# Key units that multiply both memory parts at once, and three expert loads moved to ScalarE's queue

## The chip, the cores and the metric

The kernel runs on one core of a Trainium2 chip. The metric is the device time of one execution in microseconds (us), lower is better. TensorE multiplies matrices into PSUM banks, VectorE and ScalarE do elementwise work, GpSimd builds masks, and SP (SyncE) issues most of the DMA transfers. ScalarE has a DMA queue of its own. All queues feed the same 16 DMA engines.

## The reference

One decoder layer for 256 prompt tokens and 8 sample tokens that share their weights (float32):

```
kv = rmsnorm(mem, g_mem) @ w_mkv              # 256 memory tokens -> keys (512), values (512)
z  = rmsnorm(x, g_mix) @ w_in                 # u, v, p, q and three gates of 2048
a  = gelu(u) * (tril(W_s) @ LayerNorm(gelu(v)) + b_s)
b  = multi-scale causal pooling of p, per-group linear map, scale
c  = attention of q (4 heads of 128) over the keys and values
h  = x + (sum_i sigmoid(gate_i) * (branch_i @ w_br_i)) @ w_o
y  = h + top-1 of 4 groups, then top-2 of its 8 SwiGLU experts (2048 -> 512 -> 2048)
out = rmsnorm(y, g_final)
```

All 32 experts are read in full: 403 of the 545 MB that the DMA engines move.

## The kernel before

**Dense part.** Each float32 operand is split into a high and a low part of type float32r, and a product is three matmuls: high by high, high weights by low data, low weights by high data. The weights come in units of 1 MB (128 output columns, 16 blocks `j` of 128 rows). For a unit ScalarE writes the high half (`w_hi`), VectorE the low half (`w_lo`), TensorE multiplies; two buffers `b` alternate. Units 0 to 3 make the keys from the memory (`mem_hi`, `mem_lo`, 256 tokens), units 4 to 7 the values. Units 0 and 1 are worked on side by side in four quarters of four blocks (`first_keys`), as weights and memory arrive with them; ScalarE and VectorE make their parts in the order `first_high(0)`, `mem_high`, `first_high(1)`, and likewise the low parts. `WARM` calls of TensorE on the identity run ahead of that.

**Expert part.** The 32 experts go in 8 rounds of 4. A round is 24 chunks of 2 MB: chunks 0 to 7 and 8 to 15 are gate and up, 16 to 23 down. Two neighbouring chunks are a pair `q` (4 MB), which has one of five places, `PAIR_SLOT`: two in `ring`, one in `trunk`, two in `side`. `QUADS` lists neighbouring pairs that come in one load of 8 MB: quad 0 (pairs 0 and 1, chunks 0 to 3) and quad 5 (pairs 5 and 6, chunks 10 to 13) use both places in `side`, quad 2 (pairs 2 and 3, chunks 4 to 7) both in `ring`. TensorE counts finished chunks in `e_used`. In a middle round (1 to 6) SP waits for a count and issues: quad 5 after chunk 3, pairs 7 to 10 after chunks 5, 7, 9 and 15, pair 11 after chunk 17, and for the next round quad 0 after chunk 17, pair 4 after chunk 19, quad 2 after chunk 23. Pairs 9 and 4 lie in `trunk`, pairs 7, 8, 10 and 11 in `ring`. ScalarE in a round: silu after chunk 7, and four times a copy of a down result into `y` (after chunks 17, 19, 21 and 23) with sums of squares between them.

The first and the last round are issued by SP in other orders, which the change leaves as they are.

Of the kernel before, what the change touches and what calls it, by code (L numbers as in the profile page):

```python
# [123 lines left out]
def branch_kernel(nc, io, outs):  # L124
# [5 lines left out]
    with ctx:  # L130
# [114 lines left out]
        xn_hi, br_hi, br_lo, xn_lo = [v.rearrange("p (j t) -> p j t", j=KT) for v in three]  # L245
        mem_hi = split_part("mem_hi", TRUNK0 + KT * T, KT * NM).rearrange("p (j t) -> p j t", j=KT)
        mem_lo = split_part("mem_lo", TRUNK0 + 2 * KT * T, KT * NM).rearrange("p (j t) -> p j t", j=KT)

# [164 lines left out]
        raw_full = [sem("raw0_full"), sem("raw1_full")]  # L413
        hi_done, lo_done, br_split, br_hi_done = sem("hi_done"), sem("lo_done"), sem("br_split"), sem("br_hi_done")
        sp_step, xcol_in = sem("sp_step"), sem("xcol_in")
        lg_exp_in, lg_exp = sem("lg_exp_in"), sem("lg_exp")
# [44 lines left out]
        def _(sp):  # L461
# [386 lines left out]
        def _(act):  # L848
# [41 lines left out]
            def take_key(n):  # L890
                nc.scalar.activation(kT[:, n, :], take_z(n)[:, 0:NM], ACT.Copy).then_inc(z_done, 1)

            def take_kv(n):
                next_hi(n)
                if n < NH:
                    take_key(n)
                else:
                    act.sem_inc(z_done, 1)

# [201 lines left out]
            npass = act.value_load(npass_i[0:1, 0:1], min_val=1, max_val=9)  # L1101
            with act.Fori(0, npass) as k:
                with act.Fori(0, ROUNDS) as r:
# [34 lines left out]
        def _(dve):  # L1138
# [68 lines left out]
            for q in range(QUARTER):  # L1207
# [4 lines left out]
                first_low(1, q)  # L1212
            for n in range(-6, -3):
                split_lo(n)
# [444 lines left out]
        def _(pe):  # L1659
# [36 lines left out]
            def blk(n):  # L1696

                three_products(z(Z_V + n), n % 2, xn_hi, xn_lo, 0, KT, lo_after(n),
                               in_parts(xn_ready, 4) if n == 0 else None).then_inc(z_ready, 1)

            def memory(n):

                three_products(z(n), n % 2, mem_hi, mem_lo, 0, KT, lo_after(n - N_MKV),
                               None).then_inc(z_ready, 1)

            def values(n):

                i0, hi, lo = 4 * (n - NH), wide_hi[n % 2], wide_lo[n % 2]
                for i in range(4):
                    j = i0 + i  # L1710
                    if j == 2:
# [3 lines left out]
                    if i % 2 == 0:  # L1715
                        pe.wait_ge(lo_done, lo_after(n - N_MKV)[1] + (i // 2 + 1 - PIECES))
                    for t in range(2):
                        ps, m = aux(A_VR + t), slice(t * P, (t + 1) * P)
                        mm(ps[:, :], mem_hi[:, j, m], hi[:, i, :], start=j == 0, stop=False)  # L1719
                        mm(ps[:, :], mem_lo[:, j, m], hi[:, i, :], start=False, stop=False)  # L1720
                        ins = mm(ps[:, :], mem_hi[:, j, m], lo[:, i, :], start=False, stop=j == KT - 1)
                ins.then_inc(z_ready, 1)
# [53 lines left out]

            def first_keys(q):

                for b in range(2):
                    pe.wait_ge(*((first_lo, 2 * q + b + 1) if q < 3 else (lo_done, PIECES * (b + 1))))  # L1780
                    for j in range(4 * q, 4 * q + 4):
                        if b == 0:
                            pe.wait_ge(mem_ready, j + 1)
                        mm(bank[b][:, 0:NM], w_hi[b][:, j, :], mem_hi[:, j, :], start=j == 0, stop=False)
                        mm(bank[b][:, 0:NM], w_hi[b][:, j, :], mem_lo[:, j, :], start=False, stop=False)
                        ins = mm(bank[b][:, 0:NM], w_lo[b][:, j, :], mem_hi[:, j, :], start=False, stop=j == KT - 1)
                    if q == 1 and b == 0:
                        ins.then_inc(first_used, 1)
                    if q == 3:
                        ins.then_inc(z_ready, 1)  # L1790
# [3 lines left out]
            for q in range(QUARTER):  # L1794
                first_keys(q)
            for n in range(2, NH):
# [552 lines left out]
```

## Time and profile before

| | |
|---|---|
| median of 3 runs | 1582.59 us (1581.85 to 1582.63) |
| profiled execution, its own time | 1582.27 us |
| its span, first to last instruction | 1580.5 us |
| mean granted TensorE clock | 0.925 |
| TensorE matmul busy | 1348.8 us (85%) |
| VectorE, ScalarE, GpSimd busy | 560.1, 410.8, 20.6 us |
| DMA | 544.68 MB, 345 GB/s over the span |

Times of rows are microseconds from the span's start. The name before the arrow is written, the names after it are read. PE is TensorE, PEld its weight loads, DVE VectorE, ACT ScalarE; SPq and ACTq are DMA issues of SP and ScalarE. A matmul's own duration is longer than its step, because matmuls overlap; a pace is read from starts.

### The profile page before, as it was taken

Reading aid. Unit: us, or ns where it says so; the run is one execution under the profiler, and the core shown is the slowest. Engines: PE = TensorE matmul, PEld = TensorE weight load, DVE = VectorE, ACT = ScalarE, POOL = GpSimd, SP = SyncE. Lnnn points to the kernel's source line nnn. Section 1 sums busy time; section 2 is a strip of 40 time slices with the busy share of each in tenths; the row PEclk is TensorE's granted clock in tenths of the full one; section 3 lists DMA queues with packets and bytes.
Section 4 is the critical chain, followed back from the end, with each engine's and each line's share of the span. In section 5 each row is a group of like instructions: output and inputs, shape, how many; then the busy total and the mean of one; then the engine's idle time right before and its main releaser. Section 6 shows DMA issues by size and latency. Waiting matters only on the chain.

```text
span 1580.5 us, 24074 instructions
## 1 busy us (share of the span) xinstructions
PE 1348.8 (85%) x9985; PEld 923.5 (58%) x9985; DVE 560.1 (35%) x900; ACT 410.8 (26%) x625; POOL 20.6 (1%) x54
## 2 busy tenths in 40 slices
PE   9999999999999999999778578578487498398497
PEld 8999999999999999963222232232232132132232
DVE  6657875554555555432112112112012021021024
ACT  7545353333333344322101101102002002002003
POOL 0100000000000000010000000000000000000000
PEclk9999999999999999999989879789789789699699
DMA  9777545545555669799999999999999999999997
GB/s 370 294 266 278 161 160 187 186 159 190 182 185 186 260 235 390 278 398 421 438 433 436 433 430 440 430 430 440 431 430 439 431 431 441 428 432 440 425 430 326
DMA packets 40696, 544.68 MB, mean 345 GB/s; under 512 B 5560, under 2 KB 7736, under 8 KB 13504
## 3 DMA queue, kind: packets, MB, share of 16 engines
q1 hardware_dynamic: 40360, 543.96, 84.0%
q8 instruction: 35, 0.57, 0.1%
q14 instruction: 13, 0.11, 0.0%
q10 hardware_dynamic: 288, 0.04, 0.0%
HBM read 540.30 MB, written 3.68 MB: 344 GB/s over the span
## 4 chain that ended last, share of the span: by engine, by line
PE 68%; DMA 30%; ACT 1%; DVE 1%; issue 0%; SPq 0%; DVEq 0%; ACTq 0%
DMA ring<-in_expert_chunks 26%; PE bank L1684 12%; PE bank L1685 12%; PE bank L1686 12%; PE bank L2167 12%; DMA side<-in_expert_chunks 5%; PE bank L2170 3%; PE bank L2024 3%; PE bank L2083 3%; PE bank L2075 1%; PE bank L2062 1%; PE bank L1956 1%; PE bank L1958 0%; PE bank L1957 0%; PE bank L1719 0%; PE bank L2069 0%
## 5 line engine op out<-in xcount | busy, mean ns | idle before, releaser
L1166 DVE TENSOR_TENSOR w_lo<-ring,w_hi 128x1024 fp32r<-128x1024 f32 x216 | 255.9, 1227 | 222.8 <-ACT w_hi L865 222.2
L1684 PE MATMUL bank<-xn_hi,w_hi 128*128 128x264 f32 x1120 | 318.8, 285 | 0.0
L1685 PE MATMUL bank<-xn_lo,w_hi 128*128 128x264 f32 x1120 | 317.3, 283 | 0.0
L1686 PE MATMUL bank<-xn_hi,w_lo 128*128 128x264 f32 x1120 | 317.1, 283 | 0.0
L865 ACT ACTIVATE w_hi<-ring 128x1024 fp32r<-128x1024 f32 x216 | 217.5, 1054 | 365.4 <-PE bank L1686 313.2
L1684 PEld LDWEIGHTS bank<-xn_hi,w_hi 128*128 128x128 f32 x1120 | 210.9, 188 | 1.1 <-issue 1.0
L1685 PEld LDWEIGHTS bank<-xn_lo,w_hi 128*128 128x128 f32 x1120 | 211.1, 188 | 0.1
L1686 PEld LDWEIGHTS bank<-xn_hi,w_lo 128*128 128x128 f32 x1120 | 210.0, 187 | 0.0
L2167 PE MATMUL bank<-side 128*32 128x512 f32 x1024 | 130.3, 645 | 82.7 <-DMA side<-in_expert_chunks 82.6
L2167 PE MATMUL bank<-ring,side 128*32 128x512 f32 x752 | 102.4, 667 | 94.2 <-DMA ring<-in_expert_chunks 94.2
L1582 DVE TENSOR_SCALAR side<-bank,small 128x128 f32<-128x128 f32 x56 | 19.7, 351 | 361.6 <-PE bank L2024 361.6
L2167 PEld LDWEIGHTS bank<-side 128*32 128x32 f32 x1024 | 30.9, 115 | 155.6 <-DMA side<-in_expert_chunks 88.2
L2024 PEld LDWEIGHTS bank<-trunk,x_all 128*128 128x128 f32 (+1 forms) x672 | 86.0, 205 | 56.0 <-issue 56.0
L2167 PEld LDWEIGHTS bank<-ring,side 128*32 128x32 f32 x752 | 20.9, 116 | 142.9 <-DMA ring<-in_expert_chunks 95.0
L1106 ACT ACTIVATE side<-bank,small 128x512 f32<-128x512 f32 x8 | 5.5, 688 | 377.7 <-PE bank L2167 377.7
L2170 PE MATMUL bank<-ring,side 128*32 128x512 f32 x704 | 88.9, 620 | 15.9 <-DMA ring<-in_expert_chunks 14.3
L1111 ACT ACTIVATE side<-bank 128x512 f32<-128x512 f32 x32 | 19.1, 598 | 301.9 <-PE bank L2170 284.6
L2024 PE MATMUL bank<-trunk,x_all 128*128 128x128 f32 (+1 forms) x672 | 96.5, 296 | 0.0
L1575 DVE TENSOR_TENSOR trunk<-trunk,bank 128x512 f32<-128x512 f32 x48 | 33.0, 688 | 147.7 <-PE bank L2083 147.7
L2083 PE MATMUL bank<-side 128*128 128x512 f32 x144 | 78.3, 673 | 6.5 <-ACT side L1111 6.5
L1684 PE MATMUL bank<-br_hi,w_hi 128*128 128x264 f32 x256 | 72.6, 284 | 0.0
L1685 PE MATMUL bank<-br_lo,w_hi 128*128 128x264 f32 x256 | 72.5, 283 | 0.0
(365 smaller groups left out, 1603.7 us busy)
## 6 DMA issues: line engine op xcount, KB each, us to landing
ring<-in_dense_units SPq DMA_DIRECT2D x108, 1024.0 KB, 4.8
ring<-in_expert_chunks SPq DMA_DIRECT2D x27, 4096.0 KB, 21.8
trunk<-in_expert_chunks SPq DMA_DIRECT2D x13, 4096.0 KB, 35.1
ring<-in_expert_chunks SPq DMA_DIRECT2D x14, 2048.0 KB, 11.9
side<-in_expert_chunks SPq DMA_DIRECT2D x4, 4096.0 KB, 30.4
side<-in_expert_chunks SPq DMA_DIRECT2D x5, 2048.0 KB, 11.1
trunk<-in_expert_chunks SPq DMA_DIRECT2D x5, 2048.0 KB, 15.9
ring<-in_expert_chunks SPq DMA_DIRECT2D x5, 1024.0 KB, 8.8
```

What stands on the lines that cost most here:

```text
L865: nc.scalar.activation(w_hi[b][:, js, :], raw[b][:, js, :], ACT.Copy).then_inc(hi_done, 1)
L1111: nc.scalar.activation(y[:, n % 2, :], bank[2 + n][:, :], ACT.Copy).then_inc(y_ready, 1)
L1166: V.tensor_tensor(w_lo[n % 2][:, js, :], raw[n % 2][:, js, :], w_hi[n % 2][:, js, :], ALU.subtract).then_inc(lo_done, 1)
L1575: V.tensor_tensor(xv, xv, like(t, bank[7 - (job + t) % 2][p0:p1, :]), ALU.add).then_inc(aux_done, 1)
L1582: V.tensor_scalar(xgT[:, 2 * q, :], bank[7][:, 0:P], gffnr[:, 2 * q:2 * q + 1], None, ALU.mult).then_inc(even_taken, 1)
L1684: mm(ps[:, 0:n], w_hi[b][:, j, :], x_hi[:, j, :], start=j == k0, stop=False)
L1685: mm(ps[:, 0:n], w_hi[b][:, j, :], x_lo[:, j, :], start=False, stop=False)
L1686: ins = mm(ps[:, 0:n], w_lo[b][:, j, :], x_hi[:, j, :], start=False, stop=j == k1 - 1)
L2024: ins = mm(bank[b][:, 0:P], xr[0:n, t, j, :], P01f[0:n, t, :], start=t == 0, stop=t == 2)
L2083: mm(ps[0:cnt, :], PwT[:, t0:t0 + cnt], y[:, n % 2, :], start=True, stop=True).then_inc(aux_ready, 1)
L2167: ins = mm(bank[c // 8][sl, :], xgT[:, j, sl], weights(c, jj, e, first), start=j == 0, stop=j == KT - 1)
L2170: ins = mm(bank[2 + n][sl, :], hT[:, j, sl], weights(c, jj, e, first), start=j == 0, stop=j == 3)
```

## The change

It has two parts.

*Key units.* `mem_hi` and `mem_lo` become the two halves of one tensor with a view that has both for a block `j` side by side, so that the high weights meet both in one matmul of 512 columns; the low weights still meet `mem_hi` alone. The two halves of the result stand in one bank (`KEY_BANK`, four banks for four units), ScalarE copies the first to `kT`, and VectorE adds the second (`add_key`). In units 0 and 1 the order of blocks and waits is rewritten, with waits for the single parts. A value unit runs its high products ahead of the low ones in each half, and the column spread for x moves from the third block to the second value unit. `WARM` goes from 11 to 9.

*Expert loads.* Quad 0, pair 4 and quad 2 of the next round are issued in ScalarE's loop, behind its copies of `y` number 0, 1 and 3, which wait for the same counts of `e_used`. ScalarE's loop body is written out for the first and the last round without loads.

```diff
-WARM = 11
+WARM = 9
+KEY_BANK = (0, 1, 4, 5)
...
+        mem_f = split_part("mem", TRUNK0 + KT * T, 2 * KT * T).rearrange("p (s n) -> p s n", s=2)
+        mem_both = mem_f[:, :, 0:KT * NM].rearrange("p s (j t) -> p j s t", t=NM)
+        mem_hi, mem_lo = mem_both[:, :, 0, :], mem_both[:, :, 1, :]
...
-                    quad_after(0, 17, at, bass.ds(r + 1, 1))
-                    pair_after(4, 19, at, bass.ds(r + 1, 1))
-                    quad_after(2, 23, at, bass.ds(r + 1, 1))
...
+            def next_quad(q, r):
+
+                act.sem_inc(second_in[q], 16)
+                act.sem_inc(second_in[q + 1], 16)
+                act.sem_inc(full[PAIR_SLOT[q + 1]], 16)
+                src = expert_chunks.rearrange("r c p n -> r (c p n)")[:, QUADS[q] * P * CHUNK:(QUADS[q] + 4) * P * CHUNK]
+                act.dma_start(quad[q].rearrange("p (o n) -> p o n", o=1),
+                              src.rearrange("r (p m) -> p r m", p=P)[:, bass.ds(r + 1, 1), :]).then_inc(full[PAIR_SLOT[q]], 16)
...
                         nc.scalar.activation(y[:, n % 2, :], bank[2 + n][:, :], ACT.Copy).then_inc(y_ready, 1)
+                        if loads and n == 0:
+                            next_quad(0, r)
+                        if loads and n == 1:
+                            next_pair(4, r)
+                        if loads and n == 3:
+                            next_quad(2, r)
...
+            with act.Fori(0, npass) as k:
+                finished_blocks(k, 0, False)
+                with act.Fori(1, ROUNDS - 1) as r:
+                    finished_blocks(k, r, True)
+                finished_blocks(k, ROUNDS - 1, False)
...
+            def add_key(n):
+
+                dve.wait_ge(key_half, n + 1)
+                V.tensor_tensor(kT[:, n, :], kT[:, n, :], bank[KEY_BANK[n]][:, NM:2 * NM], ALU.add).then_inc(z_done, 1)
+
+            split_lo(-6)
+            split_lo(-5)
+            add_key(0)
+            add_key(1)
+            split_lo(-4)
+            add_key(2)
             dve.wait_ge(x_sqrt, 1)
             root_diag(rx, 2, 5)
             split_lo(-3)
+            add_key(3)
...
+            def key_high(b, n, j, start=False):
+
+                mm(bank[KEY_BANK[n]].rearrange("p (s t) -> p s t", s=2), w_hi[b][:, j, :], mem_both[:, j, :, :], start=start, stop=False)
+
+            def key_low(b, n, j, stop=False):
+
+                return mm(bank[KEY_BANK[n]][:, 0:NM], w_lo[b][:, j, :], mem_hi[:, j, :], start=False, stop=stop)
...
+                j0 = 4 * q
+                first_ready(q, 0, True)
+                for j in range(j0, j0 + 4):
+                    pe.wait_ge(mem_hi_done, j + 1)
+                    key_low(0, 0, j)
+                for j in range(j0, j0 + 3):
+                    high(0, j)
+                first_ready(q, 1, False)
+                for j in range(j0, j0 + 3):
+                    high(1, j)
```

TensorE in the second quarter of units 0 and 1 (and likewise in the third and fourth). Before, the quarter of one unit goes block by block through its three products, which are 12 instructions; the rows show the first blocks of it:

```order
L1784 MATMUL bank<-mem_hi,w_hi_49 128x256
L1785 MATMUL bank<-mem_lo,w_hi_49 128x256
L1786 MATMUL bank<-mem_hi,w_lo_51 128x256
L1784 MATMUL bank<-mem_hi,w_hi_49 128x256
L1785 MATMUL bank<-mem_lo,w_hi_49 128x256
L1786 MATMUL bank<-mem_hi,w_lo_51 128x256
```

And the same quarter of both units after the change, complete (`w_lo_51` and `w_hi_49` are unit 0's low and high weights, `w_lo_52` and `w_hi_50` unit 1's):

```order
L1745 MATMUL bank<-mem,w_lo_51 128x256 x4
L1741 MATMUL bank<-mem,w_hi_49 128x512 x3
L1741 MATMUL bank<-mem,w_hi_50 128x512 x3
L1886 MATMUL bank<-mem,w_hi_49 128x512
L1741 MATMUL bank<-mem,w_hi_50 128x512
L1745 MATMUL bank<-mem,w_lo_52 128x256 x4
```

24 instructions of 256 columns have become 8 of 256 and 8 of 512; unit 0's low products stand first, unit 1's last.

SP at the end of a middle round before: pair 11, then quad 0, pair 4 and quad 2, each behind a wait (ISA rows are waits and semaphore writes, the register rows compute the count), and the loop's branch:

```order
L594 DMA ring<-in_expert_chunks 128x8192
L667 ISA
L667 DMA side<-in_expert_chunks 128x16384
L658 REGISTER_ALU
L601 ISA
L601 DMA trunk<-in_expert_chunks 128x8192
L663 REGISTER_ALU
L667 ISA
L667 DMA ring<-in_expert_chunks 128x16384
L703 REGISTER_ALU
L703 COMPARE_AND_BRANCH
```

After the change SP branches right behind pair 11, so that quad 5 of the next round is what it waits for next. Pair 4 stands on ScalarE between its second copy of `y` (L1127) and the sums of squares (L1143):

```order
L1127 ACTIVATE side<-bank 128x512
L1117 ISA
L1117 DMA trunk<-in_expert_chunks 128x8192
L1141 REGISTER_ALU
L1143 ACTIVATE side,small<-trunk 128x512
```

Quad 0 and quad 2 stand likewise behind the first and the fourth copy. The loads, their sizes and the buffers are the same; the queue is another.

## Rows read from the trace of the kernel before

**Rows 1.** The page: busy tenths of the DMA engines in 40 slices of the span.
```profile
DMA  9777545545555669799999999999999999999997
```

**Rows 2.** By stage: us; PE, PEld, DVE, ACT, POOL busy; clock; DMA share; GB/s.
```profile
0.80:1.80 1.00, 0.21 (x1) 0.21 (x2) 0.27 (x8) 0.53 (x1) 0.76 (x4) 1.00 0.00 0
...
800.00:1000.00 200.00, 149.48 (x938) 53.56 (x930) 33.96 (x64) 24.72 (x52) 0.00 (x0) 0.86 1.01 435
```

**Rows 3.** Waits of TensorE from 7 to 690 us: total, times, longest.
```profile
PE bank L1784 <- DVE mem_lo L1173: 0.3, 1, 0.3
```

**Rows 4.** Timeline of SP's issues: start, us, instruction.
```profile
966.52 0.33 SPq L594 DMA_DIRECT2D ring<-in_expert_chunks  x1
967.25 0.33 SPq L667 DMA_DIRECT2D side<-in_expert_chunks  x1
977.61 0.33 SPq L601 DMA_DIRECT2D trunk<-in_expert_chunks  x1
993.25 0.33 SPq L667 DMA_DIRECT2D ring<-in_expert_chunks  x1
```

**Rows 5.** DMA issues from 960 to 1010 us: KB, us to landing.
```profile
ring<-in_expert_chunks SPq DMA_DIRECT2D x1, 4096.0 KB, 20.7
trunk<-in_expert_chunks SPq DMA_DIRECT2D x1, 4096.0 KB, 38.6
side<-in_expert_chunks SPq DMA_DIRECT2D x1, 39.3
ring<-in_expert_chunks SPq DMA_DIRECT2D x1, 42.3
```

**Rows 6.** Timeline of TensorE at the round's end: start, us, instruction.
```profile
989.20 2.78 PE L2170 MATMUL bank<-ring,side 128*32 128x512 f32 x24
991.80 1.05 PE L2158 MATMUL bank<-ring,side 128*32 128x256 f32 x16
...
1006.60 3.64 PE L2167 MATMUL bank<-side 128*32 128x512 f32 x16 [12.71 <-DMA side<-in_expert_chunks]
```

**Rows 7.** Timeline of TensorE in the key and value units.
```profile
11.04 0.28 PE L1785 MATMUL bank<-mem_lo,w_hi 128*128 128x256 f32 x1
...
16.20 0.28 PE L1786 MATMUL bank<-mem_hi,w_lo 128*128 128x256 f32 x1
...
19.12 0.39 PE L1684 MATMUL bank<-mem_hi,w_hi 128*128 128x256 f32 x1
...
35.13 0.40 PE L1719 MATMUL bank<-w_hi,mem_hi 128*128 128x512 f32 x1
...
44.66 0.39 PE L1719 MATMUL bank<-w_hi,mem_hi 128*128 128x512 f32 x1
```

**Rows 8.** Timeline of VectorE there; in brackets the idle time before.
```profile
15.21 1.67 DVE L1173 SCALAR_TENSOR_TENSOR mem_lo<-ring,small,mem_hi 128x256 fp32r<-128x256 f32 x4
16.79 0.68 DVE L1205 TENSOR_TENSOR w_lo<-ring,w_hi 128x512 fp32r<-128x512 f32 x1
...
28.57 2.36 DVE L1166 TENSOR_TENSOR w_lo<-ring,w_hi 128x1024 fp32r<-128x1024 f32 x2 [3.14 <-ACT w_hi L865]
32.01 0.18 DVE L1178 RECIPROCAL small<-small 128x3 f32<-128x3 f32 x1 [1.08 <-ACT small L930]
...
36.29 3.29 DVE L1187 SCALAR_TENSOR_TENSOR x_all<-x_all,small,bank 128x264 f32<-128x264 f32 x8 [0.70 <-DMA x_all<-in_x_cols]
```

**Rows 9.** Timeline of ScalarE: its second DMA issue, and a copy of y.
```profile
31.69 0.34 ACTq L931 DMA_DIRECT2D side<-in_gain_cols  x1
...
966.19 0.60 ACT L1111 ACTIVATE side<-bank 128x512 f32<-128x512 f32 x1 [30.52 <-PE bank L2170]
```

**Rows 10.** DMA queues (q1 SP's, q10 ScalarE's): packets, MB, share; 3:3.5, then 33:35.
```profile
q1 hardware_dynamic: 42, 0.17, 94.7%
q10 hardware_dynamic: 43, 0.01, 9.5%
...
q1 hardware_dynamic: 71, 0.74, 86.8%
```

More of the change, by code:

```diff
@@ L890, in take_key @@
             def take_key(n):
[L891 removed]
+                act.wait_ge(z_ready, n + 1)
+                nc.scalar.activation(kT[:, n, :], bank[KEY_BANK[n]][:, 0:NM], ACT.Copy).then_inc(key_half, 1)
             def take_kv(n):
@@ L897, in take_kv @@
                 else:
+                    act.wait_ge(z_done, n)
                     act.sem_inc(z_done, 1)
@@ L1101, in _, with next_pair, finished_blocks @@
             npass = act.value_load(npass_i[0:1, 0:1], min_val=1, max_val=9)
-            with act.Fori(0, npass) as k:
-                with act.Fori(0, ROUNDS) as r:
+            def next_quad(q, r):
[5 more added lines that the diff above has]
+                              src.rearrange("r (p m) -> p r m", p=P)[:, bass.ds(r + 1, 1), :]).then_inc(full[PAIR_SLOT[q]], 16)
+            def next_pair(q, r):
+                s = PAIR_SLOT[q]
+                act.sem_inc(second_in[q], 16)
+                act.dma_start(pair[s].rearrange("p (o n) -> p o n", o=1), pair_v[:, q, bass.ds(r + 1, 1), :]).then_inc(full[s], 16)
+            def finished_blocks(k, r, loads):
                     it = k * ROUNDS + r
@@ L1212, in _ @@
                 first_low(1, q)
-            for n in range(-6, -3):
-                split_lo(n)
+            def add_key(n):
[7 more added lines that the diff above has]
+            add_key(2)
             dve.wait_ge(x_sqrt, 1)
@@ L1714, in values @@
                         spread(A_R, ((2, 0, P), (3, P, P), (4, TP, TS)))
[L1715 to L1721, printed above, removed]
+                    pe.wait_ge(hi_done, PIECES * n + p + 1)
+                    for i in (2 * p, 2 * p + 1):
+                        for t in range(2):
+                            ps, m = aux(A_VR + t), slice(t * P, (t + 1) * P)
+                            mm(ps[:, :], mem_hi[:, i0 + i, m], hi[:, i, :], start=i0 + i == 0, stop=False)
+                            mm(ps[:, :], mem_lo[:, i0 + i, m], hi[:, i, :], start=False, stop=False)
+                    pe.wait_ge(lo_done, PIECES * n + p + 1)
+                    for i in (2 * p, 2 * p + 1):
+                        for t in range(2):
+                            ps, m = aux(A_VR + t), slice(t * P, (t + 1) * P)
+                            ins = mm(ps[:, :], mem_hi[:, i0 + i, m], lo[:, i, :], start=False, stop=i0 + i == KT - 1)
                 ins.then_inc(z_ready, 1)
@@ L1775, in sample_values, with first_ready @@
                 return ins
-            def first_keys(q):
-                for b in range(2):
+            def first_ready(q, b, lo):
+                if lo:
                     pe.wait_ge(*((first_lo, 2 * q + b + 1) if q < 3 else (lo_done, PIECES * (b + 1))))
[L1781 to L1790, printed above, removed]
+                else:
+                    pe.wait_ge(*((first_hi, 2 * q + b + 1) if q < 3 else (hi_done, PIECES * (b + 1))))
@@ new lines, in first_high, with first_quarter @@
+            def first_high(b, j, s):
+                mm(bank[b][:, s * NM:(s + 1) * NM], w_hi[b][:, j, :], mem_both[:, j, s, :], start=j + s == 0, stop=False)
+            def first_quarter():
+                first_ready(0, 0, False)
+                for j in range(4):
+                    pe.wait_ge(mem_hi_done, j + 1)
+                    first_high(0, j, 0)
+                    if j == 0:
+                        first_ready(0, 0, True)
+                    key_low(0, 0, j)
+                    if j:
+                        pe.wait_ge(mem_ready, j)
+                        first_high(0, j - 1, 1)
+                first_ready(0, 1, False)
+                for j in range(4):
+                    first_high(1, j, 0)
+                    if j < 3:
+                        first_high(1, j, 1)
+                pe.wait_ge(mem_ready, 4)
+                first_high(0, 3, 1)
+                first_high(1, 3, 1)
+                first_ready(0, 1, True)
+                for j in range(4):
+                    key_low(1, 1, j)
@@ new lines, in later_quarter, with high @@
+            def later_quarter(q):
+                def high(b, j):
+                    pe.wait_ge(mem_ready, j + 1)
+                    key_high(b, b, j)
+                j0 = 4 * q
+                first_ready(q, 0, True)
+                for j in range(j0, j0 + 4):
+                    pe.wait_ge(mem_hi_done, j + 1)
+                    key_low(0, 0, j)
+                for j in range(j0, j0 + 3):
[3 more added lines that the diff above has]
+                    high(1, j)
+                pe.wait_ge(mem_ready, j0 + 4)
+                ins = mm(bank[0].rearrange("p (s t) -> p s t", s=2), w_hi[0][:, j0 + 3, :], mem_both[:, j0 + 3, :, :],
+                         start=False, stop=q == 3)
+                if q == 1:
+                    ins.then_inc(first_used, 1)
+                if q == 3:
+                    ins.then_inc(z_ready, 1)
+                high(1, j0 + 3)
+                first_ready(q, 1, True)
+                for j in range(j0, j0 + 4):
+                    ins = key_low(1, 1, j, j == KT - 1)
+                if q == 3:
+                    ins.then_inc(z_ready, 1)
@@ L1792, in _ @@
             for _ in range(WARM):
                 mm(bank[7][:, 0:P], ident[:, :], ident[:, :], start=True, stop=True)
-            for q in range(QUARTER):
-                first_keys(q)
+            first_quarter()
+            for q in range(1, QUARTER):
+                later_quarter(q)
             for n in range(2, NH):
```

20 lines of the change are left out of this document (13 added, 7 removed).

## The prediction

> **What bounds the kernel now.** I read the page first, then busy time by stage, then the two places that the diff touches. On the page the DMA engines are busy in every slice from some 690 us on, and not before [rows 1]. The stage table puts the DMA share from 800 to 1000 us at 1.01, at 435 GB/s, with TensorE busy in 149 of 200 us [rows 2]. Before that it is the other way: TensorE's waits between 7 and 690 us come to 0.3 us in all [rows 3]. So the dense part is bound by TensorE, the expert part by bytes, and the two edits lie one in each.
>
> How the byte bound works in a middle round: SP issues seven loads, of which the last four matter here [rows 4]. Issue plus time to landing [rows 5] gives pair 11, the round's last, at 966.52 + 20.7 = 987.2, quad 0 at 967.25 + 39.3 = 1006.6, pair 4 at 977.61 + 38.6 = 1016.2 and quad 2 at 993.25 + 42.3 = 1035.6. The steps are 19.35 us for a quad of 8 MB and 9.65 us for a pair of 4 MB, with nothing between them. Back from pair 11 by one step, pair 10 landed at 977.5. A round of twelve pairs takes 12 x 9.67 = 116.0 us. TensorE waits 12.7 us for quad 0 [rows 6]; that costs nothing, since the engines move bytes meanwhile. What would cost is a time in which no load can be issued because its buffer isn't free. Now each load is issued with much still queued: quad 2 at 993.25, when pair 4 is to land only 23 us later.
>
> **Part 1: the key units.** The high weights of a key unit now meet both memory parts in one instruction of 512 columns. At 256 columns 43 steps go from 11.04 to 16.20 us, 0.120 us each; at 512 columns 42 steps go from 35.13 to 44.66 us, 0.227 us each [rows 7]. A pair of instructions saves 2 x 0.120 - 0.227 = 0.013 us. 56 of the 64 pairs are joined (not the first quarter's 8): 24 in units 0 and 1, 32 in units 2 and 3, which give 0.42 us.
>
> The first two units are bound by what ScalarE and VectorE deliver as well. TensorE starts sooner in the new order, on high parts, but the last low weights of unit 1 are ready only at 16.79 + 0.68 = 17.47 us [rows 8]. Before, its last 12 matmuls follow that, and unit 2 starts at 19.12 [rows 7]. In the new order the last memory part comes at 15.21 + 1.67 = 16.88; I take it that TensorE is done with the rest of unit 0 by then. It runs 3 joined steps, 2 joined steps and 4 low ones: 16.9 + 5 x 0.227 + 4 x 0.120 = 18.5. The gain there is 0.6, at most 19.12 - 17.47 - 0.48 = 1.2, at least nothing. Sum: 0.6 + 0.42 = **1.0 us earlier**, bounds 0.4 to 1.6.
>
> What is added hides. VectorE gets four additions of 256 columns from PSUM; the nearest row is 3.29 us for 8 of 264 columns, 0.41 each. Two stand in an idle time of 3.14 us before the split at 28.57, one in that of 1.08 before 32.01, the last before 36.29, where VectorE waits 0.70 us for a load [rows 8]. That last gap has 0.3 us to spare; without any of this cover 4 x 0.41 = 1.6 us would go. The column spread moves behind value unit 4, 12 instructions later (2.7 us): it lands near 36, still before 36.29. The warm-up loses two calls, and real work begins where they end, so I take nothing for it. If the clock rose later, eight matmuls at half the pace would cost 8 x 0.120 = 1 us. With no wait up to 690 us, the 1.0 us carries into the expert part, whose first loads TensorE's progress releases.
>
> **Part 2: the three loads.** ScalarE waits for the same counts of `e_used` as SP did, after its copy of y, which began at 966.19 and took 0.60 [rows 9]. So quad 0 is issued near 967.1, as before, and quad 2 some 0.6 us behind its count. An issue takes ScalarE 0.34 us [rows 9], and it is mostly idle. What changes is the order of service: the rest of pair 10 and pair 11 in SP's queue, quad 0 and pair 4 in ScalarE's, share the same engines.
>
> How two queues share can be read where ScalarE's queue had work before [rows 10]: from 3 to 3.5 us 42 packets of SP's queue were moved and 43 of ScalarE's, though SP's were some twenty times as long. So they alternate packet for packet, whatever the size. A packet is one partition's line, 32 KB in a pair and 64 KB in a quad, 8 lines per engine and load, so 1.21 and 2.42 us. ScalarE's turns in quad 0 are then twice as long as SP's.
>
> The first such round by hand. The program's first issues, at 0.8 us, had moved nothing by 1.80 [rows 2], so an issue needs over 1 us to its first byte, and I take 1.7; the sharing starts at 968.8. Pair 10 has 7 lines left then (977.5 - 968.8 = 8.7 us), pair 11 has 8; ScalarE has 8 long lines and then 8 short ones. Strictly one by one, pair 10 lands at 968.8 + 7 x 3.63 = 994.2, quad 0 at 997.8, pair 11 at 997.8 + 7 x 2.42 = 1014.7; pair 4 lands at 1016.2 as before, since the same bytes are moved without a gap. Quad 2 needs the ring buffers of pair 10 and pair 11. After pair 11 lands TensorE needs 991.80 + 1.05 - 989.20 = 3.65 us for what is left of the round, and 1.8 more after a long wait (16 matmuls take 3.64 us at 1006.60, against 2.78 for 24 [rows 6]); ScalarE takes 0.6 for y, the issue 1.7. That is **7.7 us** from pair 11's landing to quad 2's first byte, and the other buffers are full. Pair 11 leads pair 4 by only 1.5 us, so the engines idle some 6.2 us.
>
> The other bound: ScalarE's second load was issued at 31.69 [rows 9], and from 33 to 35 us 71 packets were moved, all SP's [rows 10], 4 to 5 on each engine. With four lines of pair 10 let through first, pair 10 lands at 984.5, quad 0 at 1002.7 and pair 11 at 1009.9: the lead is 6.3, the idle time 1.4 us. I take **4.0 us a round**, near the middle, as no row has lines of this size in two queues. Six middle rounds (1 to 6) give 24 us. It is not won back, since the bytes that follow are the same.
>
> A rule of the Trainium skill bears on this. "DMA: Bandwidth & Descriptors", section "Queues, rings and completion order": a DMA engine goes round the queues that have work, but drains a whole packet, typically 9 to 17 descriptors, before it switches. That it goes round agrees with 42 against 43. That it drains so many descriptors would make a load's 8 lines one turn; the sum would then be 1581.3 in place of 1605.3.
>
> **Sum.** Against the profiled execution (1582.27, span 1580.5; the median of the runs is 1582.59): 1582.3 - 1.0 + 24 = **1605.3 us**.
>
> **Rivals.**
> 1. *Not slower: load by load.* If the engines switch only after a whole load, or keep a load's lines of the older queue ahead, pair 10 lands at 977.5, quad 0 at 996.9, pair 11 at 1006.5: its lead is 9.7 us. Idle time begins where the lead falls under 7.7. Then only part 1 is left, 1581.3. For it: the 71 packets without one of ScalarE's. Against it: 42 beside 43 in half a microsecond.
> 2. *Equal bytes.* If long lines are cut finer, each queue gets half: pair 10 lands 2 x 8.7 us after 968.8, at 986.2, and pair 11 19.3 later, at 1005.5. The lead is 10.7, no idle time, 1581.3 too. Against it: equal counts of unequal packets.
> 3. *Slower still.* If quad 2 is so late in the following rounds that it shares the engines with quad 5 of SP's queue, the waits add up and a round loses more than 6.3 us: 1582.3 - 1.0 + 6 x 6.3 = 1619 and more.
> 4. *Faster.* Part 1's bound of 1.6 us alone gives 1580.7. A real gain needs more than 435 GB/s from two queues, or a longer gain at the start; for neither do I see a row.
>
> **How the numbers follow.** 0.2% is 3.2 us, about what a measurement of this kernel can tell from no change. Forecast 0.58 (own range 1590 to 1618: 6 x 1.4 and 6 x 6.2 us), rivals 1 and 2 together 0.26, rival 3 0.08, rival 4 0.08. So slower 0.66, same 0.26, faster 0.08. The range must reach to rivals 1 and 2; it leaves out most of 3 and 4: 1580 to 1618.
>
> **What would show it.** Right: in a middle round the DMA share drops for 2 to 6 us after pair 4's landing; TensorE's wait for quad 0 is gone and there are waits of over 7 us for pair 10 and pair 11; the period is 117 to 122 us; quad 2 is issued more than 26 us after quad 0 (993.25 - 967.25). Unit 2 begins near 18.5 us. Wrong: a period of 116 us with the share at 1.00, which would mean that pair 11 kept its lead; or an opening that is no shorter.

## The result, and the profile after

| | before | after |
|---|---|---|
| median of 5 runs, in turn on one chip | 1581.95 us (1581.61 to 1582.63) | 1613.17 us (1612.20 to 1614.36) |
| ratio, 95% interval | | 1.0195 [1.0183, 1.0207] |
| profiled span | 1580.5 us | 1610.5 us |
| mean granted TensorE clock | 0.925 | 0.923 |
| TensorE matmul busy | 1348.8 us | 1345.5 us |

The change costs 31.2 us; 1605.3 was forecast, with 1590 to 1618 as the forecast's own range. TensorE has 3 us less work and ends 30 us later, so the loss is waiting.

The timeline of TensorE in the changed kernel: start, us, instruction, and in brackets the wait before it. The first three rows are the opening (units 0, 2 and the first value unit). The others are waits at the end of a middle round (pair 10, pair 11) and at the start of the next (quad 2): all three for the first, two for the second, quad 2 alone for the third and for the sixth (round 7's).

```profile
6.04 0.55 PE L1843 MATMUL bank<-mem,w_hi 128*128 128x256 f32 x1 [0.23 <-ACT mem L883]
...
18.48 2.00 PE L1741 MATMUL bank<-mem,w_hi 128*128 128x512 f32 x8
...
29.65 0.40 PE L1772 MATMUL bank<-w_hi,mem 128*128 128x512 f32 x1
...
874.78 1.94 PE L2278 MATMUL bank<-ring,side 128*32 128x512 f32 x8 [14.57 <-DMA ring<-in_expert_chunks]
...
896.58 5.35 PE L2278 MATMUL bank<-ring,side 128*32 128x512 f32 x24 [8.50 <-DMA ring<-in_expert_chunks]
...
930.05 3.22 PE L2275 MATMUL bank<-ring,side 128*32 128x512 f32 x16 [12.57 <-DMA ring<-in_expert_chunks]
...
995.33 1.93 PE L2278 MATMUL bank<-ring,side 128*32 128x512 f32 x8 [13.79 <-DMA ring<-in_expert_chunks]
...
1018.35 4.30 PE L2278 MATMUL bank<-ring,side 128*32 128x512 f32 x24 [8.73 <-DMA ring<-in_expert_chunks]
...
1170.12 3.64 PE L2275 MATMUL bank<-ring,side 128*32 128x512 f32 x16 [12.57 <-DMA ring<-in_expert_chunks]
...
1531.03 3.64 PE L2275 MATMUL bank<-ring,side 128*32 128x512 f32 x16 [14.99 <-DMA ring<-in_expert_chunks]
```

Unit 2 begins at 18.48 in place of 19.12 [rows 7], and the first value unit, 30.73 before, at 29.65. In a middle round the wait for quad 0 [rows 6] is gone; TensorE waits for pair 10 (874.78), pair 11 (896.58) and quad 2 (930.05).

The timeline of the issues in the changed kernel: SP's pair 11 in four of the six middle rounds, then ScalarE's quad 0, pair 4 and quad 2 in the first and quad 0 and quad 2 in the second.

```profile
849.06 0.33 SPq L597 DMA_DIRECT2D ring<-in_expert_chunks  x1
...
973.59 0.33 SPq L597 DMA_DIRECT2D ring<-in_expert_chunks  x1
...
1095.28 0.33 SPq L597 DMA_DIRECT2D ring<-in_expert_chunks  x1
...
1453.65 0.33 SPq L597 DMA_DIRECT2D ring<-in_expert_chunks  x1
...
849.13 0.36 ACTq L1110 DMA_DIRECT2D side<-in_expert_chunks  x1
860.59 0.35 ACTq L1117 DMA_DIRECT2D trunk<-in_expert_chunks  x1
903.40 0.34 ACTq L1110 DMA_DIRECT2D ring<-in_expert_chunks  x1
973.64 0.35 ACTq L1110 DMA_DIRECT2D side<-in_expert_chunks  x1
1024.02 0.34 ACTq L1110 DMA_DIRECT2D ring<-in_expert_chunks  x1
```

The same points in the kernel before: pair 11's issues (with that at 966.52 in [rows 4]), and quad 2's first matmuls of round 7.

```profile
850.44 0.33 SPq L594 DMA_DIRECT2D ring<-in_expert_chunks  x1
...
1082.55 0.33 SPq L594 DMA_DIRECT2D ring<-in_expert_chunks  x1
...
1430.70 0.33 SPq L594 DMA_DIRECT2D ring<-in_expert_chunks  x1
...
1499.73 3.64 PE L2167 MATMUL bank<-ring,side 128*32 128x512 f32 x16 [13.51 <-DMA ring<-in_expert_chunks]
```

Subtracting row from row dates the loss. The changed kernel is 1.4 us ahead at the first pair 11, then 7.1, 12.7 and, at the last, 22.95 us behind, and 31.3 us behind at quad 2 of round 7. So the first round costs 8.5 us, the second 5.7, the next three 3.4 each (10.2 over three), and 8.35 go between the last pair 11 and quad 2 of round 7. From there TensorE runs to the end with hardly a wait: 1610.5 - 1531.0 = 79.5 us after, 80.8 before.

DMA queues of the changed kernel from 978 to 988 us, with the loads of both queues open (packets, MB, share of 16 engines):

```profile
q10 hardware_dynamic: 40, 2.62, 60.5%
q1 hardware_dynamic: 41, 1.34, 31.1%
```

40 lines of 64 KB against 41 of 32 KB: the engines take one line from each queue in turn, and the quad gets twice the bytes. Then comes the idle time. The stretches around it in two rounds (us; PE, PEld, DVE, ACT, POOL busy; clock; DMA share; GB/s):

```profile
890.00:895.00 5.00, 0.00 (x0) 0.00 (x0) 0.00 (x0) 0.00 (x0) 0.00 (x0) 0.68 1.05 452
895.00:900.00 5.00, 3.42 (x18) 0.80 (x21) 0.00 (x0) 0.00 (x0) 0.00 (x0) 0.50 0.41 174
900.00:905.00 5.00, 5.00 (x42) 1.50 (x38) 0.00 (x0) 1.41 (x2) 0.00 (x0) 0.80 0.62 210
905.00:910.00 5.00, 5.00 (x44) 2.73 (x37) 0.70 (x2) 0.47 (x1) 0.00 (x0) 1.00 0.76 328
...
1020.00:1025.00 5.00, 5.00 (x46) 1.47 (x42) 0.00 (x0) 0.82 (x2) 0.00 (x0) 0.85 0.27 105
```

In the first round the shares miss 5 x (0.59 + 0.38 + 0.24) = 6.05 us, in the second 5 x 0.73 = 3.65 us. Pair 11 has just landed, pair 4 follows, and quad 2's buffers are still in use.

The engines' share over whole rounds, from one issue of pair 11 to the next, tells the same. The first row is the first middle round of the kernel before, the others are the first three of the changed kernel:

```profile
850.44:966.52 116.08, 84.75 (x539) 32.04 (x539) 18.75 (x37) 12.36 (x27) 0.00 (x0) 0.84 1.00 433
...
849.06:973.59 124.53, 84.35 (x539) 30.59 (x539) 18.74 (x37) 12.34 (x27) 0.00 (x0) 0.84 0.95 407
973.59:1095.28 121.69, 83.99 (x547) 31.29 (x547) 18.75 (x37) 12.33 (x27) 0.00 (x0) 0.85 0.97 418
1095.28:1214.72 119.44, 82.52 (x547) 30.77 (x539) 18.73 (x37) 12.33 (x27) 0.00 (x0) 0.86 0.98 421
```

Against 433 GB/s the first round lacks 124.53 x (433 - 407) / 433 = 7.5 us of bytes, the second 4.2 and the third 3.3. The rest of the 8.5 and the 5.7 us is not idle time: 50.7 and 50.9 MB move in these two stretches, where a round has 50.3, so that less is left to move at the next issue of pair 11.

### The profile page after: what moved, and what is told of

Same layout as the page of the kernel before. It is cut to its first block, busy times and chain, and to the rows that moved or that the text cites. A ratio compares the mean times of both kernels' runs of the same rounds, so it can differ in the third digit from the quotient of the medians.

```text
span 1610.5 us, 23944 instructions
## 1 busy us (share of the span) xinstructions
PE 1345.5 (84%) x9925; PEld 915.8 (57%) x9925; DVE 561.2 (35%) x904; ACT 410.2 (25%) x625; POOL 19.6 (1%) x54
## 4 chain that ended last, share of the span: by engine, by line
PE 65%; DMA 31%; DVE 1%; issue 1%; ACT 1%; DVEq 0%; ACTq 0%; SPq 0%
DMA ring<-in_expert_chunks 31%; PE bank L1722 11%; PE bank L1723 11%; PE bank L1724 11%; PE bank L2275 11%; PE bank L2278 5%; PE bank L2132 3%; PE bank L2183 2%; PE bank L2191 1%; PE bank L2170 1%; PE bank L2124 1%; PE bank L1741 1%; DMA ring<-in_dense_units 1%; PE bank L1745 1%; PE bank L2064 1%
## 5 line engine op out<-in xcount | busy, mean ns | idle before, releaser
L2278 PE MATMUL bank<-ring,side 128*32 128x512 f32 x704 | 102.0, 701 | 140.0 <-DMA ring<-in_expert_chunks 134.6
L2275 PE MATMUL bank<-ring,side 128*32 128x512 f32 x752 | 102.0, 665 | 91.2 <-DMA ring<-in_expert_chunks 91.2
L2278 PEld LDWEIGHTS bank<-ring,side 128*32 128x32 f32 x704 | 20.1, 121 | 206.0 <-DMA ring<-in_expert_chunks 143.6
L2275 PE MATMUL bank<-side 128*32 128x512 f32 x1024 | 121.0, 607 | 6.7 <-DMA side<-in_expert_chunks 6.6
L1127 ACT ACTIVATE side<-bank 128x512 f32<-128x512 f32 x32 | 19.1, 597 | 366.3 <-PE bank L2278 277.6
L2275 PEld LDWEIGHTS bank<-ring,side 128*32 128x32 f32 x752 | 20.9, 116 | 139.9 <-DMA ring<-in_expert_chunks 91.4
```

The source lines that it names most:

```text
L2275: ins = mm(bank[c // 8][sl, :], xgT[:, j, sl], weights(c, jj, e, first), start=j == 0, stop=j == KT - 1)
L2278: ins = mm(bank[2 + n][sl, :], hT[:, j, sl], weights(c, jj, e, first), start=j == 0, stop=j == 3)
```

## The experiments

Ratios are against the kernel before on the same chip. The first two undo one part each, one adds warm-up calls, three move one load alone, and the others change how the queues meet.

**Which part.** The key units alone (in the changed kernel the three loads go back to SP):

```diff
                     last_pair_load(bass.ds(r, 1))
+                    quad_after(0, 17, at, bass.ds(r + 1, 1))
+                    pair_after(4, 19, at, bass.ds(r + 1, 1))
+                    quad_after(2, 23, at, bass.ds(r + 1, 1))
...
-                        if loads and n == 0:
-                            next_quad(0, r)
...
```

> The key units as changed, the three loads back on SP's queue. If the two parts are independent, the opening keeps what the changed kernel shows there (unit 2 begins at 18.48 us in place of 19.12, the value units about 1.1 us earlier) and the middle rounds go back to 116.06 us: about 1581.0 us, ratio 0.9993, with TensorE's wait for quad 0 near 12.7 us again. If the opening's gain is lost before the expert part (absorbed by a DMA that doesn't move with it), 1582.0, ratio 1.0000. Rival: part of the 31 us lies in the key units; then clearly over 1583.

Measured: 1581.66 us, ratio 0.9995 [0.9986, 1.0004]. Unit 2 begins at 18.63 us; at quad 2 of round 7 nothing of the gain is left (timeline of TensorE of this kernel, against 1499.73 before):

```profile
1499.91 3.64 PE L2252 MATMUL bank<-ring,side 128*32 128x512 f32 x16 [13.82 <-DMA ring<-in_expert_chunks]
```

The loss isn't in the key units. Whether the whole kernel gains the 0.5 us is below what this comparison can tell.

The loads alone (in the kernel before, the changes of the second part as in the diff ahead):

> The kernel before with only the three loads moved to ScalarE's queue. Parts independent: 1613.2 + 1.0 = 1614.2 us, ratio 1.0204, middle rounds of 119.4 us after a first of 124.5 and a second of 121.7. Rival, the parts work against each other (the shorter opening makes the first sharing worse): clearly less than 1612.

Measured: 1612.25 us, ratio 1.0188 [1.0172, 1.0203], 0.9 us less than the changed kernel and not the 1.0 more that was expected; the run-to-run spread of both (1610.8 to 1613.8, 1612.2 to 1614.4) is larger than either. The three loads carry the loss.

The key units with two warm-up calls more, in one run:

```diff
-WARM = 9
+WARM = 11
```

> The key units alone with eleven warm-up calls in place of nine. If the two calls fewer cost nothing, the first real matmul begins when its data is there, 6.2 us or a little later, and unit 2 at 18.5 to 18.7 us as with nine. Rival, the slow steps of the first real matmuls (0.18 to 0.34 us in place of 0.12) delay the key units: with eleven unit 2 begins earlier, by up to 0.5 us.

Measured: 1581.72 us in one run, unit 2 at 18.50 us: the two calls make no difference that this run shows.

**One load alone.** From the changed kernel, two of the three loads go back to SP behind pair 11, in their old order; here for quad 0 alone:

```diff
                     last_pair_load(bass.ds(r, 1))
+                    pair_after(4, 19, at, bass.ds(r + 1, 1))
+                    quad_after(2, 23, at, bass.ds(r + 1, 1))
...
-                        if loads and n == 1:
-                            next_pair(4, r)
-                        if loads and n == 3:
-                            next_quad(2, r)
```

> The changed kernel with quad 0 alone on ScalarE's queue; pair 4 and quad 2 back on SP's, behind pair 11. By line-by-line turns, in the times of the kernel before: pair 10 lands at 994.2 and quad 0 at 997.8 as predicted, but then nothing is left in ScalarE's queue, and pair 11's 7 last lines go one behind the other: 997.8 + 7 x 1.21 = 1006.3, 9.9 us ahead of pair 4 (1016.2), more than the 7.7 us that quad 2 needs: no idle time, 1581 us, ratio 0.9993; at most 1 to 2 us a round if TensorE's backlog behind pair 10 delays it, 1592. Rival, each load on ScalarE costs its share of 32 us: about 1592 and no less.

> The changed kernel with pair 4 alone on ScalarE's queue; quad 0 and quad 2 back on SP's, behind pair 11. By line-by-line turns: pair 4, issued at 977.6, overtakes quad 0 and takes turns with pair 11's 6.5 last lines, which lands at 979.3 + 6.5 x 2.42 = 995; quad 0 comes last, at 1016. Quad 2 is issued near 1001, 15 us before that: no idle time, 1581 us, ratio 0.9993, and TensorE's wait for quad 0 grows from 12.7 to about 20 us. Rival, each load costs its share: about 1592.

> The changed kernel with quad 2 alone on ScalarE's queue. By line-by-line turns quad 2, issued at 993.25, takes turns with quad 0's last 4.8 lines, so quad 0 lands near 994.9 + 4.8 x 4.84 = 1018 in place of 1006.6; quad 5 can be issued 13.5 us behind that, 1032, its first byte 1.7 us later, 1033.7, just before the queues are empty at 1035.6: no idle time or very little, 1581 to 1585 us, ratio 0.9993 to 1.002. Rival, each load costs its share: about 1592.

Measured: quad 0 alone 1582.67 us, 1.0013 [1.0000, 1.0027]; pair 4 alone 1583.00, 1.0004 [0.9995, 1.0014]; quad 2 alone 1582.11, 1.0000 [0.9990, 1.0010]. None costs a share of 32 us. The order of landings did change, where line-by-line turns put them. TensorE with quad 0 alone (first matmuls on pair 10, then pair 11):

```profile
991.19 1.93 PE L2276 MATMUL bank<-ring,side 128*32 128x512 f32 x8 [16.22 <-DMA ring<-in_expert_chunks]
...
1005.71 2.78 PE L2276 MATMUL bank<-ring,side 128*32 128x512 f32 x24 [0.98 <-DMA ring<-in_expert_chunks]
```

With pair 4 alone (pair 11, then quad 0):

```profile
994.35 4.95 PE L2276 MATMUL bank<-ring,side 128*32 128x512 f32 x24 [5.26 <-DMA ring<-in_expert_chunks]
1016.09 3.47 PE L2273 MATMUL bank<-side 128*32 128x512 f32 x16 [14.89 <-DMA side<-in_expert_chunks]
```

With quad 2 alone (quad 0):

```profile
1015.44 3.64 PE L2273 MATMUL bank<-side 128*32 128x512 f32 x16 [22.43 <-DMA side<-in_expert_chunks]
```

Expected were 994.2 and 1006.3, 995 and 1016, and 1018; the waits grow to 16 and 22 us and cost nothing, because the engines move other bytes meanwhile (with pair 4 alone, at 434 GB/s from 990 to 1020 us). Only the wait for quad 0 in the second of them was off (14.9 against 20: pair 11 stalls TensorE first).

**Quad 0 and pair 4 together**, quad 2 on SP:

```diff
                     last_pair_load(bass.ds(r, 1))
+                    quad_after(2, 23, at, bass.ds(r + 1, 1))
...
-                        if loads and n == 3:
-                            next_quad(2, r)
```

> The changed kernel with quad 0 and pair 4 on ScalarE's queue and quad 2 back on SP's. If pair 11 is late because both stand beside it, this alone gives the whole loss: 1613 us, ratio 1.0195, rounds of 119.4 us with an idle time of 3 to 4 us before quad 2. Rival, quad 2's place on ScalarE's queue costs as well (it stands beside quad 5 or comes behind the last copy of y): 2 us a round less loss, about 1600. Rival, each load costs its share: about 1602.

Measured: 1624.57 us, 1.0268 [1.0251, 1.0285], more than with all three. Two loads that are free one by one cost 42 us as a pair: both stand beside pairs 10 and 11, and only then, by the prediction's reckoning, does pair 11 lose its lead over pair 4. The stretches around quad 2's issue (1028.40) show the idle time of 5 x (0.30 + 0.38 + 0.33) = 5.05 us in a second round, against 3.65 above:

```profile
1020.00:1025.00 5.00, 2.96 (x16) 0.80 (x20) 0.00 (x0) 0.00 (x0) 0.00 (x0) 0.50 0.70 301
1025.00:1030.00 5.00, 5.00 (x42) 1.43 (x38) 0.00 (x0) 1.86 (x2) 0.00 (x0) 0.83 0.62 210
1030.00:1035.00 5.00, 5.00 (x43) 2.66 (x36) 0.70 (x2) 0.02 (x1) 0.00 (x0) 1.00 0.67 288
```

That quad 2's own place on ScalarE's queue costs is refuted; there it even spares some. Why is only argued: with quad 2 on SP, pair 10 is used 24.5 us after quad 0's issue in this round (975.75 to 1000.24), against 21.7 (973.64 to 995.33), so more of the older queue was still to come when the turns began.

**The order kept on ScalarE's queue, in part.** Pair 11 is issued there too, ahead of quad 0:

```diff
-                    sp.wait_ge(e_used, at + (FREED_BY[PAIRS - 1] + 1))
-                    last_pair_load(bass.ds(r, 1))
...
                         if loads and n == 0:
+                            this_last(r)
                             next_quad(0, r)
```

> The changed kernel, with pair 11 issued by ScalarE as well, right ahead of quad 0, so that it stands ahead of quad 0 and pair 4 in the same queue; only pair 10 is left in SP's queue then. If pair 11 is late because loads of another queue overtake it: pair 10 shares with pair 11 line by line (7 lines of 32 KB against 8), lands at 968.8 + 2 x 8.7 = 986.2 in the times of the kernel before, pair 11 at 987.2 as before, quad 2 is issued some 15 us before pair 4 has landed, no idle time: 1581 us, ratio 0.9993, rounds of 116.1 us. Rival, it is the issuing on ScalarE (late, or between its own work): one load more there, so 1613 or more. Rival, two queues together deliver fewer bytes: still some pair 10 shared, a loss of 0 to 5 us a round, 1585 to 1613.

Measured: 1608.59 us, 1.0175 [1.0161, 1.0189]; 1581 was expected. No wait for pair 11 is left in this round, but the loss has moved: quad 2, issued at 999.07, is now waited for 25 us. TensorE at quad 2 in two rounds:

```profile
1168.17 3.64 PE L2282 MATMUL bank<-ring,side 128*32 128x512 f32 x16 [25.14 <-DMA ring<-in_expert_chunks]
1287.47 3.64 PE L2282 MATMUL bank<-ring,side 128*32 128x512 f32 x16 [25.07 <-DMA ring<-in_expert_chunks]
```

The queues from 1025 to 1045 us:

```profile
q1 hardware_dynamic: 64, 4.19, 48.4%
q10 hardware_dynamic: 64, 4.19, 48.4%
```

I had left out that SP's quad 5 then meets quad 2 in ScalarE's queue (issued at 1022.77): it takes half of the engines, is needed later, and once both are there nothing is queued behind them. In this round quad 2's first matmul is at 1049.21, and some 6 us later the share falls (us; PE, PEld, DVE, ACT, POOL busy; clock; DMA share; GB/s):

```profile
1055.00:1060.00 5.00, 5.00 (x45) 2.23 (x38) 0.78 (x3) 0.00 (x0) 0.00 (x0) 1.00 0.56 184
```

The two rows of TensorE are 119.30 us apart, 3.3 more than before. Both queues together move 8.38 MB in 20 us, 419 GB/s against 435 [rows 2], so two queues give no more bandwidth than one.

**Lines of 32 KB.** Quad 0 and quad 2 on ScalarE as two loads each; TensorE waits for both halves:

```diff
-                act.dma_start(quad[q].rearrange("p (o n) -> p o n", o=1),
-                              src.rearrange("r (p m) -> p r m", p=P)[:, bass.ds(r + 1, 1), :]).then_inc(full[PAIR_SLOT[q]], 16)
+                rows = src.rearrange("r (p m) -> p r m", p=P)
+                for half, done in enumerate((full[PAIR_SLOT[q]], second_in[q])):
+                    m = slice(half * 2 * CHUNK, (half + 1) * 2 * CHUNK)
+                    act.dma_start(quad[q].rearrange("p (o n) -> p o n", o=1)[:, :, m],
+                                  rows[:, bass.ds(r + 1, 1), m]).then_inc(done, 16)
```

> The changed kernel with quad 0 and quad 2 each issued by ScalarE as two loads of 4 MB, one behind the other, so that a line is 32 KB instead of 64 KB; TensorE still waits for the whole quad. If queues take turns line by line, each queue gets half the bytes: pair 10 lands at 968.8 + 2 x 8.7 = 986.2 in the times of the kernel before, pair 11 at 1005.1 to 1005.5, 10.7 us ahead of pair 4 (1016.2), against 7.7 us from its landing to quad 2's first byte: no idle time at first, 1581 us, ratio 0.999; if the lag builds up over rounds, up to 1 us a round, 1587. If the queues share by bytes already, or the loss comes from ScalarE's issuing, nothing changes: 1613.

Measured: 1648.58 us, 1.0410 [1.0393, 1.0426], the slowest of all and against both expectations. The place is again quad 2 beside quad 5, whose lines have stayed at 64 KB. TensorE at quad 2 in two rounds (126.16 us apart):

```profile
1187.37 3.64 PE L2279 MATMUL bank<-ring,side 128*32 128x512 f32 x16 [33.21 <-DMA ring<-in_expert_chunks]
1313.53 3.64 PE L2279 MATMUL bank<-ring,side 128*32 128x512 f32 x16 [34.81 <-DMA ring<-in_expert_chunks]
```

The queues from 1030 to 1050 us:

```profile
q1 hardware_dynamic: 95, 6.23, 71.8%
q10 hardware_dynamic: 96, 2.62, 30.4%
```

Equal turns (80 lines of 32 KB and 16 packets of under 512 bytes against 95 lines of 64 KB), and now SP's long lines take 6.23 MB where the quad that TensorE waits for gets 2.62. Once quad 2 is there the engines stand still (in this round its first matmul is at 1060.94):

```profile
1060.00:1065.00 5.00, 4.06 (x18) 1.19 (x19) 0.00 (x0) 0.00 (x0) 0.00 (x0) 0.50 0.00 0
```

To see whether it is the line, quad 5 gets short lines as well:

```diff
-                    quad_after(5, 3, at, bass.ds(r, 1))
+                    sp.wait_ge(e_used, at + 4)
...
+                    for half, done in enumerate((full[PAIR_SLOT[5]], second_in[5])):
+                        m = slice(half * 2 * CHUNK, (half + 1) * 2 * CHUNK)
+                        sp.dma_start(quad[5].rearrange("p (o n) -> p o n", o=1)[:, :, m],
+                                     quad_rows(QUADS[5])[:, bass.ds(r, 1), m]).then_inc(done, 16)
```

> The kernel with short lines for quad 0 and quad 2 (1648.6 us, where TensorE waits up to 34.8 us for quad 2), with SP's quad 5 also issued as two loads with lines of 32 KB. If the queues take turns line by line, quad 2's 32 KB lines got only a third of the engines beside quad 5's 64 KB lines; with equal lines they get half: the wait for quad 2 falls to near the 25.4 us of the run with pair 11 on ScalarE, where both had 64 KB lines, and the loss per round from 10.2 to 2 to 4 us: 1600 to 1612 us. If the queues share by bytes, nothing changes: 1648.

Measured: 1614.57 us, 1.0207 [1.0191, 1.0222], 2.6 us over the expected range. The later middle rounds do as expected (TensorE at quad 2, 118.86 us apart, 2.8 over 116.05):

```profile
1168.06 3.64 PE L2285 MATMUL bank<-ring,side 128*32 128x512 f32 x16 [25.93 <-DMA ring<-in_expert_chunks]
1286.92 3.64 PE L2285 MATMUL bank<-ring,side 128*32 128x512 f32 x16 [25.96 <-DMA ring<-in_expert_chunks]
```

What is over comes at both ends: the first two of these stretches from quad 2 to quad 2 take 122.28 and 118.40 us, and the last, to round 7, 127.01. There the wait for quad 2 is 35.3 us; it meets SP's loads of the last round, which this edit doesn't touch.

**One queue.** All seven loads of a middle round on ScalarE, in SP's old order, between its own work:

```diff
-                with sp.Fori(1, ROUNDS - 1) as r:
...
             def finished_blocks(k, r, loads):
                     it = k * ROUNDS + r
+                    if loads:
+                        act.wait_ge(e_used, it * CPR + (CREDIT + 4))
+                        this_quad(5, r)
+                        act.wait_ge(e_used, it * CPR + (CREDIT + 6))
+                        this_pair(7, r)
...
+                    if loads:
+                        for q in (8, 9, 10):
+                            act.wait_ge(e_used, it * CPR + (CREDIT + 1 + FREED_BY[q]))
+                            this_pair(q, r)
...
                         if loads and n == 0:
+                            this_pair(11, r)
                             next_quad(0, r)
```

> All seven loads of a middle round on ScalarE's queue, in the order in which SP issued them before; SP issues only what comes ahead of round 1's quad 5 and round 7's own loads. If the loss is a matter of two queues (later loads taking turns with earlier ones), it is gone: rounds of 116.1 us, each load landing as in the kernel before, 1581 us plus two places where the queues still meet, quad 5 of round 1 beside SP's pairs 2 and 3, and quad 2 of round 7 beside SP's pairs of that round, up to 5 us each: 1581 to 1591 us. Rival, issuing on ScalarE costs in itself, now with seven loads in place of three: 1613 or more.

Measured: 1592.44 us, 1.0070 [1.0056, 1.0084], 1.4 us over the expected range, and far from 1613. TensorE at quad 2 in rounds 2, 6 and 7:

```profile
921.03 3.64 PE L2297 MATMUL bank<-ring,side 128*32 128x512 f32 x16 [13.88 <-DMA ring<-in_expert_chunks]
...
1385.20 3.64 PE L2297 MATMUL bank<-ring,side 128*32 128x512 f32 x16 [13.88 <-DMA ring<-in_expert_chunks]
...
1510.88 3.64 PE L2297 MATMUL bank<-ring,side 128*32 128x512 f32 x16 [23.49 <-DMA ring<-in_expert_chunks]
```

Four rounds take (1385.20 - 921.03) / 4 = 116.04 us each: no loss at all with seven issues on ScalarE. Nearly all of the 10 us comes where the queues still meet: from quad 2 of round 6 to that of round 7 it is 125.68 us, 9.6 more than a round. There, from 1485 to 1505 us, each queue moved 86 lines, ScalarE's of 64 KB and SP's of 32 KB.

## Why the prediction was right, and where it was off

**Part 1, right in the trace, not seen in the time.** Unit 2 was put at 18.5 us; it begins at 18.48 in the changed kernel, and between 18.36 and 18.78 in every kernel that has the new units. The value units begin 1.1 us earlier (0.9 with the key units alone), where 1.0 was predicted. The path to 18.5 was a little other than forecast: VectorE's last memory part is there at 14.99 + 1.67 = 16.66 us and holds nothing up, since TensorE has been running its last eight joined steps from 16.15 on (TensorE of the changed kernel):

```profile
16.15 1.55 PE L1741 MATMUL bank<-mem,w_hi 128*128 128x512 f32 x6
```

So that the number fits so well is in part luck. The sentence that failed is that the 1.0 us carries into the expert part and so to the end: with the key units alone quad 2 of round 7 begins at 1499.91 against 1499.73, and the ratio's interval holds 1. In that kernel the first expert loads are issued from 687.84 us (688.20 before) and quad 5 of round 1 at 780.46 (780.39 before), but in the changed kernel, whose dense part is the same, at 687.45 and 779.22. One trace of each doesn't settle where the gain goes.

**Part 2, the mechanism as forecast.** Turns line by line, pairs 10 and 11 late by the overtaking loads, quad 2 issued 54 and 50 us after quad 0 (over 26 was asked), the share down behind pair 4, the wait for quad 0 gone: all there. Only the first period is outside of the 117 to 122 us that were named: the periods are 124.5, 121.7 and then 119.4 to 119.5. The experiments tell it apart from its rivals. It isn't the issuing on ScalarE, since seven loads there run rounds of 116.04 us. Rival 1 (load by load) and rival 2 (equal bytes) fall with 40 against 41 lines and with 95 against 96 at 6.23 and 2.62 MB, and with the wait for quad 2, which goes from 34 to 26 us when the other queue's lines are halved. By the rule of the Trainium skill ("DMA: Bandwidth & Descriptors", section "Queues, rings and completion order"), that a whole packet of typically 9 to 17 descriptors is drained before the switch, a quad's 8 lines, taken as 8 descriptors, would have been one turn and the time 1581.3; the counts show turns of one line, and the measurement decides.

**The step that was mis-sized** is "I take **4.0 us a round**, near the middle", times six: "Six middle rounds (1 to 6) give 24 us". Measured: 8.5, 5.7, 3.4, 3.4, 3.4 and 8.35 us, 32.7 in all. That 4.0 lies close to the 3.4 of the later rounds is luck, since it is the middle of two bounds for the first. Three things are in the difference.
- The strict bound was the right one for the first round. In the times of the kernel before (pair 11 issued at 849.06 for 966.52: add 117.46) pair 10 is used at 992.2 and pair 11 at 1014.0; one-by-one turns gave 994.2 and 1014.7, four lines let through first 984.5 and 1009.9. The row of the 71 packets, on which the lenient bound stood, had no loads of this size. The idle time then was 6.05 us against 6.2. Of the other 2.4 us by which pair 11's next issue is late, 1.4 are idle time elsewhere in the round (7.5 us in all) and 1.0 is the time of the bytes that were moved beyond a round's. By the rows of TensorE it is quad 2 that passes the delay on: beside quad 5's lines it takes 930.05 - 903.40 = 26.7 us from its issue to its first matmul, where it takes 21.8 in the kernel with quad 2 on SP's queue, ahead of quad 5.
- The price isn't the same in each round. From quad 0's issue to pair 10's first matmul it is 25.65 us in the first round, 21.69 in the second, where the idle time is 3.65 us, and 18.2 in the third; from there on a round costs 3.4. That less of the older queue is left when the turns begin, because more than a round's bytes were moved in each of the first two, fits this, and was not tried by itself.
- The end has a term of its own, which stood only in rival 3 (quad 2 sharing the engines with SP's next loads). The 8.35 us are no whole round: they lie between pair 11's issue and quad 2. The same stretch takes 1170.12 - 1095.28 = 74.8 us in the third round and 1531.03 - 1453.65 = 77.4 in the sixth, so some 2.5 us belong to the end. In the middle rounds quad 2 and quad 5 meet as well (issued at 903.40 and 916.38 in the first), but from quad 2 TensorE comes to the next issue of pair 11 sooner (44.6 us behind the row at 1170.12, 47.0 from 919.55 to 966.52 in the kernel before); in round 7 nothing after quad 2 waits for bytes, so its delay goes straight to the end. With all loads on one queue that place costs 9.6 us, for a wait of 23.49 us against 13.88.

So the sum is -1.4 + 32.7 - 1.3 = 30.0 us of span, where the last term is the ring wait of 1.1 us at the end that the kernel before had and this one no longer has, and 0.2 that are not placed. The 1.4 us at the first pair 11 aren't shown to be part 1's: that issue comes at 850.44 us in the kernel before, at 850.63 with the key units alone and at 851.41 with the loads alone.

What stays open: where part 1's gain goes, why the first two rounds cost more than the later ones, and why quad 2 on SP makes the pair of quad 0 and pair 4 dearer (the last two argued, not shown). No kernel here beats the one before beyond the noise of its comparison.

## What to carry to other kernels

When a stream is bound by bytes and its buffers free up in order, a load's place in line is part of the design: a second queue doesn't add bandwidth, it lets later loads overtake earlier ones, and the price appears where a late load holds up the next issue. Judge such a move by the lead of the load that frees the next buffer against the time to turn it round (here forecast as 1.5 against 7.7 us), and for all moved loads together: each alone cost nothing that could be told from noise, two of them 42 us. If transfers must share, the size of their lines sets their shares.

## What the runs showed of the hardware

- Two queues on the same 16 DMA engines took turns one line at a time over stretches of 10 and 20 us, whatever the line: 40 against 41 (64 and 32 KB), 64 against 64 (64 KB both), 86 against 86 (64 and 32 KB), 95 against 96 (64 KB against 32 KB and a few words).
- A stall costs TensorE more than the wait. After waits of 14.6 and 8.5 us pair 11's 24 matmuls took 5.35 us against 2.78 [rows 6], 2.6 us more where 1.8 was reckoned; TensorE was idle from 890 to 895 us, and the granted clock from 895 to 900 was 0.50, the lower of its two levels (1.2 and 2.4 GHz). From pair 11's first matmul to quad 2's issue it is 6.8 us there and 5.7 in the second round; the engines' idle time lies in the later part of that stretch and just behind it.
